# Two-layer decoder trunk: order of work at the opening, the layer-1 heads, the router and the end

### What does this kernel compute?

```python
def odd_mixer(h, w_in, ...):
    ...
    h_tilde = mlstm_chunkwise(q, k, vh, log_i, log_f)      # 8 heads x 128
    hc = og * h_tilde
    hc = rms_norm(hc, hnorm_g.reshape(MLSTM_HEADS, MLSTM_HEAD_DIM))
    return hc.reshape(b_, s_, MLSTM_WIDTH) @ w_out

def moe_swiglu(h, router, e_gate, e_up, e_down):
    logits = (h @ router).astype(jnp.float32)
    top_vals, top_idx = lax.top_k(logits, TOP_K)           # 2 of 8
    gates = jax.nn.softmax(top_vals, axis=-1)
    combine = ...                                          # gate of each token for each expert
    y = jnp.zeros_like(h)
    for e in range(N_EXPERTS):
        y = y + combine[..., e:e + 1] * swiglu(h, e_gate[e], e_up[e], e_down[e])
    return y

    x = x + odd_mixer(rms_norm(x, l1_norm1_g), ...)
    x = x + moe_swiglu(rms_norm(x, l1_norm2_g), l1_router, l1_e_gate, l1_e_up, l1_e_down)
return rms_norm(x, final_norm_g)
```

### Which lines change?

Five parts. (1) At the opening the transposes of the token tiles no longer stand behind the copies of the parameter columns, which move to another PSUM bank and between the two tiles' scalings; the first piece of weights is split in two halves. (2) In layer 1, transposing the second pair of heads moves behind the last head's scores, on TensorE and on ScalarE, and `keep_busy` shrinks there. (3) The router's transposes take the tokens before they are scaled, and the logits are multiplied with each token's scale instead. (4) Slot positions are signalled ahead of the counts, which go to a bank of their own, and the gate arithmetic moves behind the slots. (5) VectorE branches before the last additions, which wait on a register's value; the final norm's squares start for each tile by itself, and the fourth partial sum has a bank of its own.

```diff
@@ -720,9 +723,9 @@
                     act.wait_ge(x_in, 16 * TT)
-                elif i == 4:
-                    act.wait_ge(moe_done, 1)
                 for t in range(TT):
+                    if i == 4:
+                        act.wait_ge(moe_done, 2 * (t + 1))
                     if i == 2:
@@ -767,7 +770,9 @@
             norm_hi(0, range(4))
-            hi(0)
+            wait_split_input(act, 0)
+            for n, part in enumerate((slice(0, HALF // 2), slice(HALF // 2, HALF))):
+                act.activation(l_w[:, 0, 0, part], half_tile(0, 0)[:, part], ACT.Copy).then_inc((first_hi, lhi_ready)[n], 1)
             norm_hi(0, range(4, KD))
@@ -888,8 +893,8 @@
             for h in range(H + 2):
-                if h in (6, 7):
-                    heads_hi(h - 6)
+                if h == 6:
+                    heads_hi(0)
                 if h < H:
@@ -898,6 +903,8 @@
                                    bias=S3(16)[:, 1, h:h + 1]).then_inc(dec_ready, 1)
+                if h == 7:
+                    heads_hi(1)
                 if h >= 2:
@@ -910,10 +917,10 @@
             norm_squares(3)
+            act.wait_ge(slots_zeroed, 16 * ROUNDS * NE)
+            norm_gains(3)
             act.wait_ge(xn_ready, 8)
             act.dma_start(gfin[:, :], final_norm_g.partition_broadcast(P)).then_inc(gfin_in, 16)
-            act.wait_ge(slots_zeroed, 16 * ROUNDS * NE)
-            norm_gains(3)
             act.wait_ge(diff_ready, 1)
@@ -1054,16 +1061,21 @@
-            norm_scale(0)
+            norm_scale(0, (0,))
+            norm_var(0, 1)
+            dve.wait_ge(prm_T, 1)
+            dve.tensor_copy(prm[:, 0:N_ROWS1], ps[0][:, 0:N_ROWS1]).then_inc(prm_ready, 1)
+            dve.tensor_copy(dww[:, 0:N_ROWS2], ps[0][:, P:P + N_ROWS2]).then_inc(prm_ready, 1)
+            norm_rows(0, 1)
             dve.tensor_copy(cur[:, :], ss[:, 2, :]).then_inc(lo_ready, 2 * RING)
-            dve.wait_ge(prm_T, 1)
-            dve.tensor_copy(prm[:, 0:N_ROWS1], ps[7][:, 0:N_ROWS1]).then_inc(prm_ready, 1)
-            dve.tensor_copy(dww[:, 0:N_ROWS2], ps[7][:, P:P + N_ROWS2]).then_inc(prm_ready, 1)
...
             norm_lo(0, range(4))
-            lo(0)
+            for n, part in enumerate((slice(0, HALF // 2), slice(HALF // 2, HALF))):
+                dve.wait_ge((first_hi, lhi_ready)[n], 1)
+                dve.tensor_tensor(l_w[:, 0, 1, part], half_tile(0, 0)[:, part], l_w[:, 0, 0, part].bitcast(F32),
+                                  ALU.subtract).then_inc((first_lo, llo_ready)[n], 1)
             norm_lo(0, range(4, KD))
@@ -1298,16 +1310,17 @@
             add_residual(2, (1, 2, 3, 0), (3,))
+            dve.wait_ge(slots_zeroed, 16 * ROUNDS * NE)
+            norm_gains(3)
             norm_rows(3, 0)
...
             norm_rows(3, 1)
-            dve.wait_ge(slots_zeroed, 16 * ROUNDS * NE)
-            norm_gains(3)
             dve.wait_ge(gateT_ready, 3)
...
             L, p1, oh1, oh2, l2, p2, t1, t2 = 0, 1, 2, 3, 4, 5, 6, 7
-            link(dve.tensor_copy(S(L), ps[0][:, 0:TT * NE]))
+            for t in range(TT):
+                link(dve.tensor_scalar(S3(L)[:, t, :], ps[0][:, t * NE:(t + 1) * NE], ss[:, 2, t:t + 1], None, ALU.mult))
@@ -1322,13 +1335,6 @@
             dve.tensor_tensor(ss[:, 3, :], ss[:, 6, :], ss[:, 5, :], ALU.subtract).then_inc(diff_ready, 1)
-            dve.wait_ge(e2_ready, 1)
-            link(dve.tensor_scalar(ss[:, 5, :], ss[:, 4, :], 1.0, None, ALU.add))
-            link(dve.reciprocal(ss[:, 6, :], ss[:, 5, :]))
-            link(dve.tensor_tensor(ss[:, 7, :], ss[:, 4, :], ss[:, 6, :], ALU.mult))
-            link(dve.tensor_tensor(S3(t1), S3(oh1), bc(ss[:, 6, :], NE), ALU.mult))
-            link(dve.tensor_tensor(S3(t2), S3(oh2), bc(ss[:, 7, :], NE), ALU.mult))
-            link(dve.tensor_tensor(S(9), S(t1), S(t2), ALU.add))
             dve.wait_ge(pos_ready, 1)
@@ -1397,13 +1403,13 @@
-            def add_rows(r, t):
+            def add_rows(before, t, done):
                 for n in (2 * t, 2 * t + 1):
-                    dve.wait_ge(y_done, at_end(r, 4, n + 1))
+                    dve.wait_ge(y_done, before + (n + 1))
                     t, half = n // 2, n % 2
                     v = xres[:, t, half * 512:(half + 1) * 512]
-                    dve.tensor_tensor(v, v, ps[(5, 6, 7, 5)[n]][:, :], ALU.add).then_inc(y_added, 1)
+                    dve.tensor_tensor(v, v, ps[(5, 6, 7, 0)[n]][:, :], ALU.add).then_inc(done, 1)
@@ -1431,6 +1437,8 @@
                 if r is not None:
+                    for t in range(TT):
+                        add_rows(r * 4 - 4, t, y_added)
                     dve.wait_ge(comb_ready, r * TT)
@@ -1438,7 +1446,17 @@
                     first_slots()
-                    link(dve.tensor_reduce(ss[:, 3, 0:1], ps[0][:, 96:96 + NE], AX_X, ALU.max))
+                    dve.wait_ge(e2_ready, 1)
+                    link(dve.tensor_scalar(ss[:, 5, :], ss[:, 4, :], 1.0, None, ALU.add))
+                    link(dve.reciprocal(ss[:, 6, :], ss[:, 5, :]))
+                    link(dve.tensor_tensor(ss[:, 7, :], ss[:, 4, :], ss[:, 6, :], ALU.mult))
+                    link(dve.tensor_tensor(S3(t1), S3(oh1), bc(ss[:, 6, :], NE), ALU.mult))
+                    link(dve.tensor_tensor(S3(t2), S3(oh2), bc(ss[:, 7, :], NE), ALU.mult))
+                    link(dve.tensor_tensor(S(9), S(t1), S(t2), ALU.add))
+                    dve.wait_ge(counts_ready, 1)
+                    link(dve.tensor_reduce(ss[:, 3, 0:1], ps[2][:, 96:96 + NE], AX_X, ALU.max))
+                    link(dve.tensor_scalar(ss[:, 4, 0:1], ss[:, 3, 0:1], float(CAP), 4.0, ALU.is_gt, ALU.mult))
+                    link(dve.tensor_copy(flag[:, 1:2], ss[:, 4, 0:1]))
                     dve.tensor_copy(flag[:, 0:1], ss[:, 3, 0:1]).then_inc(flag_ready, 1)
@@ -1449,13 +1467,12 @@
                 dve.wait_ge(picked_added, at_end(r, 2 * TT, 2 * TT))
-                for t in range(TT):
-                    add_rows(r, t)
-                dve.wait_ge(y_added, at_end(r, 4, 4))
...
             all_rounds(dve, one_round)
-            dve.tensor_copy(flag[:, 1:2], flag[:, 0:1]).then_inc(moe_done, 1)
+            before = dve.value_load(flag[0:1, 1:2], min_val=0, max_val=4 * (ROUNDS - 1))
+            for t in range(TT):
+                add_rows(before, t, moe_done)
@@ -1477,8 +1494,8 @@
                         pe.wait_ge(res_added, 4 * (i - 1) + 1)
-                        keep_busy((6, 4)[t], (0, 0, 0, 1)[i])
-                    pe.wait_ge(ready, 2 * i + t + 1)
+                        keep_busy(((6, 4), (0, 3))[i == 3][t], (0, 0, 0, 1)[i])
+                    pe.wait_ge(ready, 4 * (i - 1) + 3 + t if i == 3 else 2 * i + t + 1)
                     for k in range(KD):
@@ -1581,11 +1598,11 @@
             pe.wait_ge(params_in, 16 * 11)
-            pe.transpose(ps[7][:, 0:N_ROWS1], rows1[0:N_ROWS1, :], ident[0:N_ROWS1, 0:N_ROWS1])
-            pe.transpose(ps[7][:, P:P + N_ROWS2], rows2[0:N_ROWS2, :], ident[0:N_ROWS2, 0:N_ROWS2]).then_inc(prm_T, 1)
+            pe.transpose(ps[0][:, 0:N_ROWS1], rows1[0:N_ROWS1, :], ident[0:N_ROWS1, 0:N_ROWS1])
+            pe.transpose(ps[0][:, P:P + N_ROWS2], rows2[0:N_ROWS2, :], ident[0:N_ROWS2, 0:N_ROWS2]).then_inc(prm_T, 1)
+
+            turn(xn, xn_ready, 0, xT_ready)
             pe.wait_ge(prm_ready, 2)
-
-            turn(xn, xn_ready, 0, xT_ready)
             pe.wait_ge(const_ready, 5)
@@ -1789,16 +1806,16 @@
             for i in range(H + 1):
+                if i < H:
+                    decay_and_scores(i)
                 if i == 7:
                     turn_heads(1)
-                if i < H:
-                    decay_and_scores(i)
                 if i >= 1:
...
             c1_split = (c1_hi, c1_lo)
-            keep_busy(5, 1)
+            keep_busy(3, 1)
             pe.wait_ge(hclo_ready, 4)
@@ -1808,16 +1825,16 @@
-            turn(xn, xn_ready, 3, xT_ready, frees=True)
+            turn(xres, res_added, 3, xT_ready, frees=True)
             hT_wait(0)
...
-            cumulate(ps[0][:, 64:64 + 2 * NE], S3(8)).then_inc(split_used, SPLITS - 1)
-            pe.matmul(ps[0][:, 96:96 + NE], ones[:, :], S3(8)[:, 0, :], start=True, stop=False)
-            pe.matmul(ps[0][:, 96:96 + NE], ones[:, :], S3(8)[:, 1, :], start=False, stop=True).then_inc(pos_ready, 1)
+            cumulate(ps[0][:, 64:64 + 2 * NE], S3(8)).then_inc(pos_ready, 1)
+            pe.matmul(ps[2][:, 96:96 + NE], ones[:, :], S3(8)[:, 0, :], start=True, stop=False).then_inc(split_used, SPLITS - 1)
+            pe.matmul(ps[2][:, 96:96 + NE], ones[:, :], S3(8)[:, 1, :], start=False, stop=True).then_inc(counts_ready, 1)
@@ -1847,9 +1864,7 @@
                     half = n % 2
-                    if n == 3:
-                        pe.wait_ge(y_added, at_end(r, 4, 1))
-                    pe.matmul(ps[(5, 6, 7, 5)[n]][:, :], combT[0:CAP, t * P:(t + 1) * P],
+                    pe.matmul(ps[(5, 6, 7, 0)[n]][:, :], combT[0:CAP, t * P:(t + 1) * P],
```

(3 more changed lines are left out.)

### Where does the old version spend its time?

One profiled execution on the slowest core, in us unless ns is written; L12 is line 12 of the kernel. 1 busy time (PEld: TensorE's weight loads), 2 busy tenths in 40 slices (PEclk: granted clock), 3 DMA queues, 4 the chain that ended last, 5 costly groups with the idle time before them and its releaser, 6 DMA issues.

```text
span 1484.5 us, 18894 instructions
## 1 busy us (share of the span) xinstructions
PE 1441.7 (97%) x7406; PEld 1210.0 (82%) x7406; DVE 1138.4 (77%) x938; ACT 956.9 (64%) x844; POOL 83.8 (6%) x107
## 2 busy tenths in 40 slices
PE   7999999999999999999999999999999999999996
PEld 6977999988877788888878888878888888888774
DVE  5874545445655788888888898888888888889985
ACT  4434443433643677877787777787787777777773
POOL 7200000003001200000000000000000000001100
PEclk9999999999999999999999999999999999999998
DMA  9611555558533799999999999999999999999970
GB/s 276 213 58 57 158 183 171 192 185 320 211 114 114 270 413 401 375 394 377 377 359 379 383 368 379 390 348 387 376 360 405 375 367 388 375 384 372 399 267 30
DMA packets 156768, 443.57 MB, mean 299 GB/s; under 512 B 7840, under 2 KB 44920, under 8 KB 156680
## 3 DMA queue, kind: packets, MB, share of 16 engines
q1 hardware_dynamic: 152040, 425.47, 75.9%
q0 software_dynamic: 4496, 16.32, 2.8%
q10 hardware_dynamic: 144, 0.52, 0.1%
HBM read 427.02 MB, written 15.27 MB: 298 GB/s over the span
## 4 chain that ended last, share of the span: by engine, by line
PE 92%; DVE 3%; ACT 2%; issue 1%; DMA 0%; POOL 0%; DVEq 0%; POOLq 0%; SPq 0%; ACTq 0%
PE bank L1890 20%; PE bank L1873 13%; PE bank L1877 13%; PE bank L1876 13%; PE bank L1543 8%; PE bank L1545 8%; PE bank L1544 8%; PE bank L1902 2%; PE bank L1651 1%; DVE w_lo L1340 1%; DVE l_w L1037 1%; PE bank L1621 1%; ACT w_hi L927 1%; ACT l_w L757 1%; PE bank L1483 0%
## 5 line engine op out<-in xcount | busy, mean ns | idle before, releaser
L1340 DVE TENSOR_TENSOR w_lo<-ring,w_hi 128x2048 fp32r<-128x2048 f32 x336 | 767.7, 2290 | 116.2 <-ACT w_hi L927 116.1
L927 ACT ACTIVATE w_hi<-ring 128x2048 fp32r<-128x2048 f32 x336 | 644.1, 1918 | 134.9 <-PE bank L1873 84.5
L1873 PE MATMUL bank<-w_hi,x_hi 128*128 128x512 f32 x896 | 355.4, 397 | 3.8 <-issue 1.8
L1877 PE MATMUL bank<-w_hi,x_lo 128*128 128x512 f32 x896 | 349.5, 390 | 0.0
L1876 PE MATMUL bank<-w_lo,x_hi 128*128 128x512 f32 x896 | 348.8, 389 | 0.0
L1037 DVE TENSOR_TENSOR l_w<-ring,l_w 128x2048 fp32r<-128x2048 f32 x63 | 144.3, 2290 | 115.5 <-ACT l_w L757 115.5
L1873 PEld LDWEIGHTS bank<-w_hi,x_hi 128*128 128x128 f32 x896 | 168.3, 188 | 42.7 <-DVE w_lo L1340 5.5
L1877 PEld LDWEIGHTS bank<-w_hi,x_lo 128*128 128x128 f32 x896 | 168.1, 188 | 36.1
L1876 PEld LDWEIGHTS bank<-w_lo,x_hi 128*128 128x128 f32 x896 | 168.5, 188 | 32.9
L757 ACT ACTIVATE l_w<-ring 128x2048 fp32r<-128x2048 f32 x63 | 120.4, 1913 | 68.5 <-PE bank L1543 56.4
L1543 PE MATMUL bank<-n_hi,l_w 128*128 128x256 f32 x544 | 152.7, 281 | 2.1 <-DVE n_lo L1029 1.8
(11 more groups left out here) (311 smaller groups left out, 1312.9 us busy)
## 6 DMA issues: line engine op xcount, KB each, us to landing
ring<-in_l_e_gate_dram SPq DMA_DIRECT2D x56, 2048.0 KB, 9.9
ring<-in_l_e_up_dram SPq DMA_DIRECT2D x56, 2048.0 KB, 9.9
ring<-in_l_e_down_dram SPq DMA_DIRECT2D x56, 2048.0 KB, 10.2
ring<-in_l_w_in_dram SPq DMA_DIRECT2D x12, 1024.0 KB, 8.6
ring<-in_l_w_gate_dram SPq DMA_DIRECT2D x11, 1024.0 KB, 5.2
ring<-in_l_w_up_dram SPq DMA_DIRECT2D x11, 1024.0 KB, 7.7
ring<-in_l_w_in_dram SPq DMA_DIRECT2D x5, 2048.0 KB, 9.3
ring<-in_l_w_down_dram SPq DMA_DIRECT2D x5, 2048.0 KB, 7.7
```

The costliest lines, as they stand in the source:

```text
L927: act.activation(split_view(w_hi, u), unit_view(s, u), ACT.Copy).then_inc(hi_ready, 1)
L1340: dve.tensor_tensor(split_view(w_lo, u), unit_view(s, u), split_view(w_hi, u).bitcast(F32), ALU.subtract).then_inc(lo_ready, 1)
L1873: last = pe.matmul(o, x_hi[:, k, :], w[0][:, kk, :], start=(k == 0), stop=False)
L1877: last = pe.matmul(o, x_lo[:, k, :], w[0][:, kk, :], start=False, stop=(k == KD - 1))
```

### How long did it take before?

| | |
|---|---|
| median of 3 runs | 1491.52 us (1489.98 to 1492.94) |
| profiled execution, its own time | 1486.26 us |
| span of that execution | 1484.5 us |
| busy: TensorE, VectorE, ScalarE | 97%, 77%, 64% |
| chain that ended last: TensorE, VectorE, ScalarE | 92%, 3%, 2% |
| 1 MB piece of the layer-0 input projection, issue to landing | 8.6 us (median of 12) |
| mean granted TensorE clock | 0.992 of full speed |

### Did it help?

New time over old: 0.9914, so faster.

| | before | after |
|---|---|---|
| median of 4 runs | 1490.75 us (1487.52 to 1492.94) | 1476.92 us (1475.36 to 1479.32) |
| ratio | | 0.9914, 95% interval 0.9894 to 0.9934 |
| span of the profiled execution | 1484.5 us | 1473.7 us |
| mean granted TensorE clock | 0.992 | 0.994 |

The medians lie 13.8 us apart, and the interval of the ratio is 10 to 16 us. The two traces lie 10.8 us apart: the profiled execution of the kernel before lay 4.5 us under the median of its runs, that of the changed kernel 1.6 us under its own. It is these 10.8 us that can be followed from stage to stage. The table gives the time between the same events in both traces; each event is the start of one instruction.

A forecast was written before the change was run, and what follows sets the result against it. TensorE (92% of the chain of waits) sets the end, so only its idle or slow stretches can win. Terms 1.5 + 5 + 1.2 + 4.3 = 12 us off 1491.5, taken as 11: 1480.5 us, range 1475 to 1487.

The forecast's parts named there:

- the 1 us taken off the sum: Whole kernel: the four terms sum to 12 us off 1491.5, but the prediction takes 11.
- Heads: Layer-1 heads to output projection: last scores run inside the 2.46 us VectorE wait, matmuls behind keep speed; 5 us of 8.
- End: Last additions: 3.85 us of branch fits VectorE's 5.89 us idle before them, first tile's squares start early; 4.3 us.
- The fear that ScalarE's own branch would be the next limit: End of the kernel: ScalarE's own branch may become the next limit; no size given.
- Router: Router: unscaled transposes gain 2.3 us, scaling logits costs 0.2, gate arithmetic and flag give about 1 back; 1.2 us left.
- Opening: Kernel start: token transposes about 2 us sooner, first weight split overlaps its own second half; 1.5 us counted.
- The way to slower that was named: Output projection and router into experts: less filler drops TensorE to its lower clock, time 1495 us; slower has chance 0.03.

### Why was the prediction right, and where a step of it was wrong?

The forecast was 11 us off 1491.5 us, from four terms: 1.5 us at the opening, 5 at the layer-1 heads, 1.2 at the router and 4.3 at the end. Measured were 13.8 us between the medians and 10.8 us between the two traces, inside the range. The main cause stands in two places, and each was undone alone. In the layer-1 heads the last head's scores now fill TensorE's wait for VectorE, which also keeps its clock up: 5.5 us between the traces, and with that part alone undone 0.9958 of the time before in place of 0.9914, a loss of 6.6 us. At the end VectorE's run-time branch stands ahead of the last additions and no longer behind them: 5.4 us between the traces, and 5.3 us back in the trace with that part alone undone. That the sum came so near owes something to luck: the opening fell 2.3 us short of its term, the heads and the end brought 1.6 us more than theirs, and the 1 us taken off the sum had no reason given.

**Heads: right, and for both reasons named.** The forecast held that the last scores would run inside TensorE's wait for VectorE, and that the matmuls behind it would keep their speed; 5 us were counted, 5.5 came. Before, TensorE idled 2.46 us, and the clock then fell to a mean of 0.57 of full speed for 8 us, most of them at 1.2 GHz; after, the clock stayed at 1.00, which is 2.4 GHz. The Trainium skill says of this, in "TensorE: Matmul & The Clock Gate", Part 1, that "the default state is throttled, and activity releases the throttle"; the trace agrees at this wait, for with ten filler matmuls in the wait of the old kernel, and nothing else, the clock stayed at 1.00 and 2.34 us were won. The remaining 3.15 us come from the order, and up to 0.45 us of them from two fewer filler matmuls: the last scores no longer stand behind the turned pair, and ScalarE takes the last decay before it splits that pair.

**End: right, a little under-sized.** 4.3 us were counted for the branch and the earlier squares, and 5.4 came. The chain of waits of the kernel before shows what stood behind the last addition (start us, duration us; DVEq is VectorE's own sequencer):

```profile
1472.06 0.55 DVEq L507
...
1472.65 0.22 DVEq L507
...
1473.05 2.83 issue
1475.88 0.17 DVE flag L1458
```

The load of the flag and the comparison are just under 1 us of that (1472.06 to 1473.04), and 2.83 us follow in which nothing is shown. The Trainium skill, "Advanced Engine Details and Errata", section "Control Flow Timing", puts a compare-and-branch at about 108 ns; the measured 3.85 us from the last addition to the flag's copy is far more, and the measurement decides. What fills the 2.83 us no run here shows; that they go with the branch is shown, as 2.78 us stand there again with the end alone undone. In the changed kernel the branch lies in the 5.82 us that VectorE waits for the last partial sums. The fear that ScalarE's own branch would be the next limit did not come true: each tile's squares start within 0.04 us of the addition that they need. The term was under-sized because it held little more than the branch: from the end of the last addition to the release of the squares it was 4.0 us before (1472.03 to 1476.04), and the first tile's squares (1.06 us), which now run beside the second tile's additions, come on top; together they make 5.1 of the 5.4 us.

**Router: right in sign and mechanism, near in size.** The forecast took 2.3 us off the way to the router's matmuls, with the tokens transposed unscaled, 0.2 us back for scaling the logits and about 1 us back for the gate arithmetic, which now stands between the slots and the first weight differences on VectorE. The router's matmuls came 2.25 us sooner. This was not undone by itself, but the timelines show where: the second tile's transposes start 1.78 us behind the last projection matmul (478.10 to 479.88), in place of 3.97 us (482.77 to 486.74). Of the 1.06 us given back ahead of the experts, 0.32 us lie ahead of the mask of chosen experts, where the logits are scaled, and 0.74 us behind it. With the gate arithmetic alone put back, the first expert matmul follows the mask by 8.34 us in place of 8.85.

**Opening: the step that failed.** 1.5 us were counted; 0.8 us came at the first projection matmul, and 0.8 us were lost on balance by the time the heads were turned. Two things were mis-sized. First, the weights landed 8.2 us after their issue, at 14.27 us, and ScalarE had begun on them at 14.47 in the kernel before, so hardly 0.2 us could be won there: the transposes that come 1.9 us sooner only made ScalarE wait 1.59 us. The two halves of the split saved 0.5 us (3.64 us in place of 4.13). Second, the clock fell to a mean of 0.5 to 0.6 near 82 us, in the first scores and convolution matmuls of layer 0, and cost 1.6 us (6.39 us between the first two blocks of scores in place of 4.78). The fall is seen in all four traces with the changed opening (the changed kernel, and it with the heads, the end or the gate arithmetic put back), where TensorE waits 1.25 to 2.17 us ahead of the first projection matmul; it is seen in none of the three with the old opening (0.32 us at most), nor in the one with the changed opening and that wait filled with seven more filler matmuls. With the opening alone undone the kernel took 1475.35 us in one run, no more than the changed kernel. So the fall went with that wait in eight traces of eight, in one of them with nothing changed but the filler; as each kernel has one trace, that is a strong hint and not a proof, and by what way a wait at 17 us acts at 82 us isn't shown. That the first scores merely came sooner doesn't account for it: with the end undone they came at 81.06 and the fall came too, while four traces with the scores at 80.20 to 80.84 had none.

**The way to slower that was named** (less filler work lets the clock fall in the output projection and the router) did not occur: the granted clock was 1.00 in every stretch from the last scores to the experts. Such a fall came, but 370 us earlier, at a place that the forecast had not looked at.

### What carries over to other kernels?

An idle stretch of TensorE can be paid twice, once as a wait and once in the slow matmuls behind it, so moving ready work into it can win twice the wait (5.5 us here for 2.46 us of idle). A run-time branch belongs ahead of the last wait for another engine, where that wait is long enough to hold it (here 5.82 us for 3.85), and not behind the last result. To start one input of a stage sooner wins only up to the arrival of the next one: read from the DMA rows when that lands before the gain is counted.

### What did the runs show of the hardware that was not expected?

Identical work in the convolution and attention of layer 0 ran at different clocks in different executions: between about 114 and 130 us the mean granted clock was 0.85 to 0.88 in three traces (before, after, and with the gate arithmetic put back) and 0.61 to 0.65 in the five others, whichever part was undone. The kernel before and the one with only its wait in the layer-1 heads filled are the same up to that wait: ahead of the stretch the second (0.63) stood 0.14 us behind the first (0.88), at 112.01 and 111.87, and behind it 3.14 us, at 132.56 and 129.42 for the same operation of ScalarE. This is one source of the 4 to 10 us by which runs of one kernel differ here, and it is why the terms above are read from stages and not from whole times. In one trace, that of the end undone, the wait of 2.17 us at the opening was followed by a fall at once (0.69 from 18 to 20 us, 0.73 from 20 to 24 us); in three others with waits of 1.25 to 1.81 us it was not.
